# Gate masks of a PEER layer: one equality for both masks on VectorE, the gate multiplied in on ScalarE

**Profiler page.** How to read it: one execution, slowest core, us unless ns; L and a number is a source line. 1 busy time by engine, 2 the same in 40 slices (tenths; PEclk the granted TensorE clock), 3 DMA queues, 4 the chain that set the end, 5 groups by cost and what they waited for, 6 DMA issues and landing times.

```text
span 2314.9 us, 35852 instructions
## 1 busy us (share of the span) xinstructions
PE 2231.1 (96%) x14109; PEld 1952.0 (84%) x14109; DVE 1680.0 (73%) x3265; ACT 910.7 (39%) x1592; POOL 714.2 (31%) x646
## 2 busy tenths in 40 slices
PE   6899998999999999999999999999999999999998
PEld 2687787889887779889999999888888888888887
DVE  4387775554455855259998998788888888878887
ACT  2334665223123425345555555333333333333332
POOL 0255773000000000026774334433333333333330
PEclk9999998999999999999999999999999999999999
DMA  8233341111113232234445568999899899899893
GB/s 292 88 103 111 119 128 46 29 29 33 46 53 109 86 125 81 91 120 135 130 143 165 191 219 295 362 325 324 316 322 320 317 324 321 315 345 323 315 326 119
DMA packets 224998, 442.36 MB, mean 191 GB/s; under 512 B 22423, under 2 KB 138304, under 8 KB 224576
## 3 DMA queue, kind: packets, MB, share of 16 engines
q1 hardware_dynamic: 177040, 270.19, 35.0%
q0 software_dynamic: 45568, 163.60, 20.0%
q10 hardware_dynamic: 2224, 6.29, 0.7%
HBM read 394.16 MB, written 45.88 MB: 190 GB/s over the span
## 4 chain that ended last, share of the span: by engine, by line
PE 46%; DVE 8%; ACT 1%; DMA 1%; issue 0%; SPq 0%; POOL 0%; ACTq 0%; POOLq 0%
PE bank L2096 22%; DVE hot_j L2338 5%; PE bank L1994 5%; PE bank L2082 4%; PE bank L2080 4%; PE bank L2081 4%; PE bank L2000 2%; PE bank L1964 2%; DVE hot_i L2333 2%; PE bank L1974 2%; PE bank L2016 1%; DMA u_raw<-in_peer_u_dram 1%; PE bank L2064 1%; DMA ug<-in_peer_u_dram,gidx 0%; DVE o_nat L2419 0%
## 5 line engine op out<-in xcount | busy, mean ns | idle before, releaser
L1926 POOL TENSOR_TENSOR ua_lo<-ua,ua_hi 128x512 fp32r<-128x512 f32 x128 | 193.9, 1533 | 389.1 <-ACT ua L2131 388.8
L1919 POOL DMA_INDIRECT ug<-in_peer_u_dram,gidx x128 | 146.1, 1142 | 335.1 <-DVE ug L2348 332.1
L2096 PE MATMUL bank<-vt_hi,wg_hi 128*128 128x512 f32 x768 | 246.2, 402 | 0.7 <-DVE wg_lo L2381 0.7
L2096 PE MATMUL bank<-vt_lo,wg_hi 128*128 128x512 f32 x768 | 237.8, 391 | 0.0
L2096 PE MATMUL bank<-vt_hi,wg_lo 128*128 128x512 f32 x768 | 237.5, 390 | 0.0
L2367 DVE TENSOR_TENSOR vt_lo<-vt_raw,vt_hi 128x1024 fp32r<-128x1024 f32 x128 | 156.4, 1222 | 101.5 <-ACT vt_hi L2217 101.5
L1948 POOL DMA_INDIRECT vg<-in_peer_v_dram,gidx x128 | 130.0, 1015 | 226.9 <-DVE g_acc L2363 217.2
L1994 PE MATMUL bank<-h_hi,ua_hi 128*128 128x384 f32 x512 | 177.4, 346 | 1.9 <-ACT ha L2144 1.9
L2080 PE MATMUL bank<-h_hi,uT_hi 128*128 128x384 f32 x512 | 177.6, 347 | 0.0
L2217 ACT ACTIVATE vt_hi<-vt_raw 128x1024 fp32r<-128x1024 f32 x128 | 135.1, 1055 | 96.7 <-PE bank L2096 95.2
L2233 ACT ACTIVATE wg_hi<-wt 128x384 fp32r<-128x384 f32 x127 | 66.9, 526 | 269.3 <-DVE wt L2377 269.3
(11 more groups left out here) (452 smaller groups left out, 5518.2 us busy)
## 6 DMA issues: line engine op xcount, KB each, us to landing
u_raw<-in_peer_u_dram SPq DMA_DIRECT2D x128, 512.0 KB
vt_raw<-in_peer_v_dram SPq DMA_DIRECT2D x128, 512.0 KB
gates<-g_stage SPq DMA_DIRECT2D x12, 2048.0 KB, 8.6
gate<-gates SPq DMA_DIRECT2D x32, 768.0 KB
pj_raw<-in_w_in_dram SPq DMA_DIRECT2D x16, 1024.0 KB, 5.4
ada_w<-in_w_ada_dram POOLq DMA_DIRECT2D x32, 512.0 KB, 4.6
hid_keep<-ha POOLq DMA_DIRECT2D x64, 192.0 KB, 4.3
hl<-hid_keep SPq DMA_DIRECT2D x64, 192.0 KB
```

What stands on the lines that cost most here:

```text
L1919: nc.gpsimd.indirect_dma_start(ug[s % RING][:], None, u_rows, bass.IndirectOffsetOnAxis(m.gidx[:, s:s + 1].bitcast(U32), 0)).then_inc(s_ug ...
L1926: nc.gpsimd.tensor_tensor(ua_lo[b % 2][:, 4 * q:4 * q + 4, :], ua[b % 2][:, 4 * q:4 * q + 4, :], ua_hi[b % 2][:, 4 * q:4 * q + 4, :].bitca ...
L2096: ins = pe.matmul(y_bank[t][q][:], w[n % 2][:, tok], v[n % 2][:, 512 * q:512 * q + 512], start=(first and i == 0), stop=(last and i == 2))
```

**Timings so far.**

| what | value |
|---|---|
| measured time, median | 2312.81 us |
| profiled execution: span | 2314.9 us |
| PE busy | 2231.1 us (96%) |
| DVE busy | 1680.0 us (73%) |
| ACT busy | 910.7 us (39%) |
| POOL busy | 714.2 us (31%) |
| first gate product on PE starts, in the chain of waits | 1232.60 us |
| last run of gate products in the chain starts, lasts | 1428.54 us, 1.88 us |

**Reference program.**

```python
def peer(xn, w_q, sub_keys, u_tab, v_tab):
    ...
    best_s, best_pos = lax.top_k(cand_s, PEER_TOPK)
    idx = jnp.take_along_axis(cand_i, best_pos, axis=-1)
    gate = jax.nn.softmax(best_s, axis=-1)
    ...
        hid = jax.nn.gelu(jnp.einsum('td,ted->te', xb, ub), approximate=False)
        return jnp.einsum('te,ted->td', hid * gb, vb)
```

**Modification.** One tensor_tensor on VectorE now compares the iota with the picked i and the picked j of four tokens (128 x 1024), into one tile `hot`. ScalarE then multiplies the gate into the second half, one activation with a per-partition scale for each token, two groups in front of the group whose bank it copies out. The picked indices are laid out by group to serve the one comparison. TensorE waits for ScalarE's product instead of VectorE's.

```diff
-    A = [m.at(f"hot_i{i}", [P, GT, P], 48 + 2 * i) for i in range(4)]
-    B = [m.at(f"hot_j{i}", [P, GT, P], 56 + 2 * i) for i in range(4)]
+    hot = [m.at(f"hot{i}", [P, 2, GT, P], 48 + 4 * i) for i in range(4)]
...
-                    last = pe.matmul(bank[n % 4][:, P * t:P * t + P], A[n % 4][:, t, :], B[n % 4][:, t, :],
+                    last = pe.matmul(bank[n % 4][:, P * t:P * t + P], hot[n % 4][:, 0, t, :], hot[n % 4][:, 1, t, :],
...
+            def scale(n):
+                act.wait_ge(z["eq"], n + 1)
+                for t in range(GT):
+                    col = slice(GT * n + t, GT * n + t + 1)
+                    half = hot[n % 4][:, 1, t, :]
+                    last = nc.scalar.activation(half, half, ACT.Copy, scale=share[:, col])
+                last.then_inc(z["ab"], 1)
...
+                groups = slice(P // GT * (t - 1), P // GT * t)
+                for k in range(2):
+                    nc.scalar.activation(pair[:, groups, k, :], bank[4][:, P * k:P * k + P].rearrange("p (n t) -> p n t", t=GT),
+                                         ACT.Copy)
+                nc.scalar.activation(share[:, P * (t - 1):P * t], bank[4][:, 2 * P:3 * P], ACT.Copy).then_inc(z["pte"], 1)
...
+                if n == 0:
+                    scale(0)
+                    scale(1)
+                if n + 2 < GROUPS:
+                    scale(n + 2)
...
-                tok = GT * n
-                v.tensor_tensor(A[n % 4][:], m.iota[:].rearrange("p (o n) -> p o n", o=1).to_broadcast([P, GT, P]),
-                                iT[:, tok:tok + GT].rearrange("p (t o) -> p t o", o=1).to_broadcast([P, GT, P]),
-                                ALU.is_equal)
-                for t in range(GT):
-                    col = slice(tok + t, tok + t + 1)
-                    ins = v.tensor_scalar(B[n % 4][:, t, :], m.iota[:], jT[:, col], gT[:, col], ALU.is_equal, ALU.mult)
-                ins.then_inc(z["ab"], 1)
+                rows = hot[n % 4][:].rearrange("p k t n -> p (k t) n")
+                v.tensor_tensor(rows, m.iota[:].rearrange("p (o n) -> p o n", o=1).to_broadcast([P, 2 * GT, P]),
+                                pair[:, n].rearrange("p k (t o) -> p (k t) o", o=1).to_broadcast([P, 2 * GT, P]),
+                                ALU.is_equal).then_inc(z["eq"], 1)
```

More of the change, by code:

```diff
@@ L1750, in phase_peer @@
     pick = [m.at(f"pick{i}", [P, 3, PH * TOPK], 170 + 1.5 * i) for i in range(2)]
-    picked = [m.at(f"picked{k}", [P, TD], 192 + 2 * k) for k in range(3)]
+    GT = 4
+    GROUPS = TD // GT
+    pair = m.at("picked_pair", [P, GROUPS, 2, GT], 192)
+    share = m.at("picked_gate", [P, TD], 195)
     m.h2n = m.at("h2n", [P, D], 202)
@@ L1757, in phase_peer @@
     x2s = [m.at(f"x2_stage{i}", [P, 512], off) for i, off in enumerate((198, 200, 112, 173))]
-    TB, GT = 32, 4
+    TB = 32
     Q = TB // GT
     BATCHES = TD // TB
-    A = [m.at(f"hot_i{i}", [P, GT, P], 48 + 2 * i) for i in range(4)]
-    B = [m.at(f"hot_j{i}", [P, GT, P], 56 + 2 * i) for i in range(4)]
+    hot = [m.at(f"hot{i}", [P, 2, GT, P], 48 + 4 * i) for i in range(4)]
     stage = [m.at(f"g_stage{i}", [P, 32, TB, 4], (64, 88)[i]) for i in range(2)]
-    iT, jT, gT = picked
     ua_hi = [m.at(f"ua_hi{i}", [P, KC, P], 80 + 4 * i, F32R) for i in range(2)]
@@ L1770, in phase_peer @@
     hst = [m.at(f"ha{i}", [P, TD], 173 + 1.5 * i) for i in range(2)]
-    z = {n: m.sem("ch_" + n) for n in "skt ske s sce ge g e pt pte fill moved ab gm ev turn uev ulo hid gelu free".split()}
+    z = {n: m.sem("ch_" + n) for n in "skt ske s sce ge g e pt pte fill moved eq ab gm ev turn uev ulo hid gelu free".split()}
     s_x2 = [m.sem(f"ch_x2{i}") for i in range(4)]
@@ L1780, in phase_peer @@
     STEPS = 10 * NA
-    GROUPS = TD // GT
     TAIL = 20
@@ L1867, in _ @@
                 if b == NA - 1:
-                    sp.wait_ge(z["ab"], 1)
+                    sp.wait_ge(z["eq"], 1)
                     for n in range(4):
@@ L1936, in _ @@
                 if b == NA - 5:
-                    pool.wait_ge(z["ab"], 1)
+                    pool.wait_ge(z["eq"], 1)
                     for s in range(RING):
@@ L2159, in picks @@
                 act.wait_ge(z["pt"], t)
-                for k in range(3):
-                    last = nc.scalar.activation(picked[k][:, P * (t - 1):P * t], bank[4][:, P * k:P * k + P], ACT.Copy)
-                last.then_inc(z["pte"], 1)
+                groups = slice(P // GT * (t - 1), P // GT * t)
[3 more added lines that the diff above has]
+                nc.scalar.activation(share[:, P * (t - 1):P * t], bank[4][:, 2 * P:3 * P], ACT.Copy).then_inc(z["pte"], 1)
             act.wait_ge(z["skt"], 1)
```

**Forecast.** The prediction took ScalarE to become the fullest engine of the gate-building stage, 6 to 10 us over; with overlap lowering this and program order adding, it put the stage 11 us longer and the kernel at 2324 us, range 2313 to 2337.

**Outcome.** The kernel now needs 0.65% more time.

The kernel after takes 2328.99 us (median of 5 runs, 2324.86 to 2334.51), the kernel before 2312.81 us (median of 5 runs, 2310.09 to 2321.77). The ratio, estimated from all these runs and so not quite the quotient of the medians, is 1.0065, 95% interval 1.0047 to 1.0083: slower by 0.65%, about 15 us.

The account below looks back on a forecast made before the run.

Parts of the forecast that it names:

- relieving VectorE returns 2 us at most: Gate-building stage: VectorE is close behind a full TensorE, so relieving it returns little more than about 2 us.
- VectorE's comparison takes at most 1.43 us a group: VectorE's masks in the gate stage: one comparison of 1024 elements takes at most 1.43 us a group, against 2.28 before.
- ScalarE would need 28 us of work for every 27 us: Gate stage: scaled copies, about 1.0 us a group, 96 us in all, make ScalarE the fullest engine, costing 6 to 10 us.
- a term that the prediction named but didn't size: ScalarE in the gate stage: part of its busy time is overlap at copy ends, which lowers its load; no size given.
- 11 forecast: Gate-building stage as a whole: forecast to become 11 us longer than its 198 us.
- Program order adds to it: ScalarE in the gate stage: copy-out waits for TensorE and the Gelu stands behind scaled copies, losing time; no separate size.
- On the other side: Gate stage: ScalarE's 65.6 us of waiting absorbs most scaled copies, TensorE regains 2 us, giving 2311 us; no separate chance.

**Why the prediction was right: ScalarE's work, more than the stage is long.**

The main cause: the 384 scaled copies made ScalarE the fullest engine of the stage that builds the gates. It was busy 112.8 of 198 us before and 211.5 of 213 us after; the kernel became 0.65% slower, about 15 us. From first to last gate product the stage grew from 197.7 to 210.9 us. Runs that changed the amount of ScalarE's work moved the time both ways. A fifth scaled copy a group, read by nobody, gave 2361.84 us against 2328.99, with ScalarE busy 234.7 of 237 us and the stage longer by another 28.0 us, the price of 96 copies. The same four copies with a constant in place of the gate tile, shorter by 0.37 us a group, gave 2317.95 us where the kernel before, run beside it, took 2313.99 (ratio 1.0016, interval 1.0002 to 1.0029), and the stage took 198.3 us, within 0.6 us of the one before. The last 0.16% isn't explained. TensorE also ran two stretches of 3 us at its lower clock after the change (see the end of this text); since ScalarE waited for TensorE only 1.5 us in the stage, that can't be the cause of more than 1.5 us.

- *TensorE and VectorE are both full, so relieving VectorE returns 2 us at most.* VectorE's relief brought nothing: it idled 84 us for TensorE after the change, and the kernel slowed down. Even with ScalarE's copies shortened, where TensorE was the limit again, the kernel was not faster than before. How much of the 2 us could be had, no run tells.
- *VectorE's comparison takes at most 1.43 us a group.* Mis-sized: it took 1.53 us in the mean, 1.23 us in the median, because those that began while GpSimd subtracted took up to 2.34 us. It did no harm: VectorE still idled 84 us.
- *ScalarE would need 28 us of work for every 27 us, 6 to 10 us too much in the stage.* The mechanism was right. The price of a copy was too low: 0.25 us, from scaled copies that read PSUM in an earlier stage; these, which read SBUF, started 0.29 us apart, 1.17 us a group in place of 1.0. With 1.17 us the same sum gives 30.0 to 30.7 us of work for 27 us, 22 to 27 us too much in the stage. Against that stands a term that the prediction named but didn't size: a copy-out that stands alone is busy 0.60 us, one that the next copy follows at once holds the engine 0.48 us, and so busy time fell away (112.8 us before and 112 us of new copies make 225 us, but 211.5 us were measured). The two errors nearly cancelled. The stage grew by 13.2 us against 11 forecast (part of it for the order, below), and the time by about 15 us, inside the range of 2313 to 2337 us; the mechanism was foreseen, but that the size came so close was luck.
- *Program order adds to it, because the Gelu stands behind scaled copies.* As a cost of its own, on top of the full engine, this isn't borne out. TensorE does lose time there, 8.4 us after the change against about 1.4 us before. But with the copies moved behind the side list, so that the Gelu had only copy-outs in front of it, TensorE lost 10.3 us at the same place and the kernel took 2330.54 us. ScalarE was busy nearly all the time in both orders, 211.5 and 210.8 of 213 us, so there was hardly any idle time that an order could have used. Only this one other order was run.
- *On the other side, ScalarE's 65.6 us of waiting could soak up the copies.* They did soak up most: about 99 us of busy time were added and the stage grew by 13.2. What didn't fit made the stage longer.

The prediction took the price of a copy from another stage. The Trainium skill, "ScalarE: Activation LUTs", section "What ACT_TABLE_LOAD costs", gives an activation 186 ns plus 0.833 ns an element, about 93 ns more for each [128,1] operand given by a pointer, and an overlap of about 93 ns between activations that follow one another; an estimate from that page is 0.29 us from start to start with a scale tile and 0.20 us without. The traces agree for these copies, from SBUF to SBUF: 1.17 us and 0.80 us for four. For the earlier stage's copies out of PSUM the measured 0.25 us is less than that estimate, and the measurement decides.

**What to carry to other kernels.**

Before moving work to an engine that looks half idle, add up that engine's work in the same stage, start to start, with the price of the very form that moves (source memory, scale operand), and compare it with the stage's length: 113 us busy of 198 looks free, but 384 small copies of 0.29 us are 112 us. Ask too how much of today's busy time will fall away when the engine's instructions follow one another without gaps; here that was about 13 us. If the sum still exceeds the stage, there is little for another order to win; the instructions have to get shorter or fewer. And where two engines are both full, don't expect much from taking work off one of them: here the other had waited for it only 0.7 us, and even the run with the shorter copies was not faster than the kernel before.

**What the runs showed of the hardware that was not expected.**

- A scale taken from a tile of one value per partition costs a ScalarE copy of 128 x 128 0.09 us: four copies took 1.17 us with it and 0.80 us with a constant, all from SBUF to SBUF.
- The source seems to matter too: with a scale tile, copies of 128 x 128 out of PSUM started 0.25 us apart in an earlier stage and copies out of SBUF 0.29 us; without one, 0.16 us (the copies of the picked indices) and 0.20 us. Function and output size were alike, but no run changed the source alone.
- VectorE's tensor_tensor with both inputs in SBUF is held up if it begins while GpSimd subtracts: 1.22 us became 2.31 us for 128 x 1024, and 0.69 us became 1.66 us for 128 x 512. In the kernel after, the 57 comparisons that began with no subtraction running took 1.21 to 1.23 us; the 39 that began during one took 1.23 to 2.34 us, 25 of them over 2.1. The kernel before was not free of it: its token-by-token comparisons took 0.33 us, but 1.29 to 1.42 us where they began during a subtraction (36 of 384). With equality and multiplication both on VectorE this made it the full engine, 217 of 222 us, and the kernel took 2334.92 us. The Trainium skill, "SBUF — State Buffer", section "Who interferes with whom", says that a VectorE instruction with two SBUF inputs contends with a GpSimd instruction that reads SBUF; the traces agree, with about 1 us for most of those held.
- After the change TensorE's clock fell twice early in the stage, each time after TensorE had stood still: 1.91 us for the first scaled mask, up to 1232.9 us, and 3.11 us for a Gelu behind a table load, up to 1249.4 us. The windows (the figure before the last two is the granted clock) show 0.50 there, the lower of the two levels, 1.2 GHz; in the rest of the stage it was 1.00, 2.4 GHz:

```profile
1233.60:1236.80 3.20, 3.20 (x18) 3.20 (x17) 1.84 (x2) 3.20 (x12) 0.00 (x0) 0.50 0.00 0
...
1250.70:1253.90 3.20, 3.20 (x16) 3.20 (x15) 2.07 (x2) 3.20 (x12) 3.12 (x2) 0.50 0.15 61
```

  The 16 records of gate products from 1250.00 us on took 3.07 us in place of 1.95. Three later waits of 1.69 us each were not followed by a fall, nor was one of 2.37 us in the run with the constant scale.
